# Causal latent attention on eight cores: 17 block pairs a head, the query of each pair chosen per core by an indirect DMA

**Profiler page.** The page is one execution under the profiler, slowest core; times in us unless marked ns, Lnnn a source line. Parts: engine busy times, 40 slices in busy tenths (PEclk is TensorE's granted clock), DMA queues, the critical chain, the costliest instruction groups (busy, mean ns, idle before and its releaser), DMA issues. The chain is left out here.

```text
span 758.1 us, 12059 instructions; the slowest of 8 cores (740.9 to 758.1 us)
## 1 busy us (share of the span) xinstructions
PE 650.5 (86%) x4918; PEld 518.1 (68%) x4918; DVE 331.6 (44%) x629; ACT 213.8 (28%) x401; POOL 182.5 (24%) x211
## 2 busy tenths in 40 slices
PE   2999959977648999899899899997399999899694
PEld 2899949965236777778777678886146767677572
DVE  3655656125315355343653554331321343331695
ACT  4233224125323312222223122232112132313341
POOL 0062792010023333423424233230000000000341
PEclk9999979988859999999999999999599999999898
DMA  7486844159855444444443543300799000000631
GB/s 208 137 231 195 243 145 139 29 199 262 279 181 172 152 140 151 137 164 151 141 151 99 203 152 141 92 26 28 209 313 339 21 1 1 0 15 1 186 148 56
DMA packets 41226, 106.80 MB, mean 141 GB/s; under 512 B 5138, under 2 KB 21074, under 8 KB 38100
## 3 DMA queue, kind: packets, MB, share of 16 engines
q1 hardware_dynamic: 37588, 85.07, 35.7%
q0 software_dynamic: 3584, 20.97, 8.1%
HBM read 93.07 MB, written 12.96 MB: 140 GB/s over the span
## 5 line engine op out<-in xcount | busy, mean ns | idle before, releaser
L158 PE MATMUL pp_ps<-kv_weights_high,pp_xh 128*128 128x512 f32 (+1 forms) x336 | 129.3, 385 | 6.2 <-DVE pp_xl L946 6.2
L159 PE MATMUL pp_ps<-kv_weights_low,pp_xh 128*128 128x512 f32 (+1 forms) x336 | 125.3, 373 | 0.0
L160 PE MATMUL pp_ps<-kv_weights_high,pp_xl 128*128 128x512 f32 (+1 forms) x336 | 124.9, 372 | 0.0
L158 PE MATMUL op_ps<-op_xh,op_wh 128*128 128x258 f32 x272 | 82.3, 303 | 15.2 <-DVE op_xl L324 13.9
L318 DVE TENSOR_TENSOR op_wl<-op_raw,op_wh 128x1024 fp32r<-128x1024 f32 x34 | 50.0, 1471 | 72.7 <-ACT op_wh L276 72.7
L159 PE MATMUL op_ps<-op_xl,op_wh 128*128 128x258 f32 x272 | 78.5, 289 | 0.0
L160 PE MATMUL op_ps<-op_xh,op_wl 128*128 128x258 f32 x272 | 78.4, 288 | 0.0
L158 PEld LDWEIGHTS pp_ps<-kv_weights_high,pp_xh 128*128 128x128 f32 x336 | 65.0, 193 | 17.1 <-DVE pp_xl L946 6.5
L160 PEld LDWEIGHTS pp_ps<-kv_weights_high,pp_xl 128*128 128x128 f32 x336 | 64.6, 192 | 10.6
L159 PEld LDWEIGHTS pp_ps<-kv_weights_low,pp_xh 128*128 128x128 f32 x336 | 64.9, 193 | 9.2
L986 DVE STREAM_TRANSPOSE pp_turned<-pp_nat 128x2048 f32<-128x2048 f32 x16 | 37.0, 2310 | 63.1 <-DMA pp_kp<-cache_kpe,keep_index 63.1
(11 more groups left out here) (295 smaller groups left out, 1074.3 us busy)
## 6 DMA issues: line engine op xcount, KB each, us to landing
op_raw<-w_tiles SPq DMA_DIRECT2D x34, 512.0 KB, 4.9
pp_xr<-x_oth_t SPq DMA_DIRECT2D x14, 512.0 KB, 5.6
pp_rows<-x_oth SPq DMA_DIRECT2D x14, 512.0 KB
qm_raw<-w_kv SPq DMA_DIRECT2D x10, 512.0 KB, 6.9
mg_w_rest<-w_out SPq DMA_DIRECT2D x9, 512.0 KB, 9.8
s_keys<-pp_latent_t SPq DMA_DIRECT2D x14, 192.0 KB, 3.1
mid_w_mem<-w_mem SPq DMA_DIRECT2D x4, 512.0 KB, 5.9
mid_w_mem<-w_mem SPq DMA_DIRECT2D x1, 2048.0 KB, 13.5
```

Source lines behind the costliest of these rows:

```text
L158: pe.matmul(out, high_w, high_x, start=start, stop=False)
L159: pe.matmul(out, high_w, low_x, start=False, stop=False)
L160: return pe.matmul(out, low_w, high_x, start=False, stop=stop)
```

**Timings so far.**

| | us |
|---|---|
| median of 3 runs | 763.5 (762.53 to 767.26) |
| span of the profiled execution, slowest core (4) | 758.1 |
| spans of all cores | 740.9 to 758.1 |
| TensorE busy, of the span | 650.5 (86%) |
| VectorE, ScalarE, GpSimd busy | 331.6, 213.8, 182.5 |

**Task.**

```python
def mla_prompt(q_lat, q_pe, ckv, kpe):
    ...
    def blk(args):
        ql, qp, i = args
        s = jnp.einsum('bqhc,bkc->bhqk', ql, ckv) + jnp.einsum('bqhr,bkr->bhqk', qp, kpe)
        qpos = i * Q_BLOCK + jnp.arange(Q_BLOCK)
        s = jnp.where(kpos[None, :] <= qpos[:, None], s.astype(jnp.float32) * MLA_SCALE, -jnp.inf)
        p = jax.nn.softmax(s, axis=-1).astype(ckv.dtype)
        return jnp.einsum('bhqk,bkc->bqhc', p, ckv)
```

**Patch.** The pairs are arranged so that exactly 17 are computed a head. Key block slot j (0 to 6) belongs on each core to one of its two query blocks only; which one depends on the core. The program stays the same on all cores, so the query of these seven pairs is fetched with an indirect DMA (table `c_pick`) into `picked`, once a head, and each pair has matmuls of its own. Slot 7 is the early block with itself, slots 8 to 16 the late block with nine key blocks, in wide matmuls. Values of slots 0 to 6 are multiplied with a latent block that is there twice, 512 columns, one copy scaled by 1 and the other by 0 (`which`), so that they are added to the right query block; both blocks of a head share one unit and one PSUM bank of accumulators. Row maxima and sums are kept for 9 parts and put together with the table `which`. The queries are stored as `s_q`, in rows that the gather can fetch. The large masks are gone.

```diff
-UNITS = [(u, h) for u in (1, 0) for h in range(HEADS)]
+WIDE = (4, 4, 3, 3, 3)
+AT = (0, 4, 8, 11, 14)
+PAIRS = sum(WIDE)
+MAXIMA = NEAR + 2
...
+    def load_latents(self, sp, t):
+        for u in range(2):
+            sp.dma_start(self.shared[:, :, u, :], t["s_lat"][:, 1:NEAR + 1, :]).then_inc(self.shared_in, 16)
+        sp.dma_start(self.latent[:, 0, :], t["s_lat"][:, 0, :]).then_inc(self.lat_in, 16)
...
@@ sync engine
-                late.load_queries(sp, t, 1)
-                for c in range(BLOCKS // CHUNK):
+                late.load_tables(sp, t)
+                for u in (0, 1):
+                    late.load_queries(sp, t, u)
+                for c in range(CHUNKS):
                     late.load_keys(sp, t, c)
...
                 sp.dma_start(mv_s[:, :, :], t["mem_v_s"]).then_inc(mem_s_in, 16)
+                late.load_latents(sp, t)
                 late.load_rest(sp, t)
...
@@ GpSimd
+                def pick_queries(n):
+                    if n >= 1:
+                        pool.wait_ge(s_ps, CHUNKS * (n - 1) + 2)
+                    for i in range(NEAR):
+                        where = bass.IndirectOffsetOnAxis(ap=late.pick[:, n, i:i + 1], axis=0)
+                        pool.indirect_dma_start(out=late.picked[:, i, :, :].rearrange("p c q -> p (c q)"), out_offset=None,
+                                                in_=t["s_q"].rearrange("u p h c q -> (u p h) (c q)"), in_offset=where).then_inc(late.picked_in, 16)
+
+                def share_latents():
+                    pool.wait_ge(late.shared_in, 32)
+                    pool.wait_ge(late.which_in, 16)
+                    for i in range(NEAR):
+                        last = pool.tensor_tensor(late.shared[:, i, :, :], late.shared[:, i, :, :],
+                                                  late.which[:, 0, :, i:i + 1].to_broadcast([P, 2, KVL]), ALU.mult)
+                    last.then_inc(late.share_ok, 1)
...
+                pool.wait_ge(late.pick_in, 16)
+                pick_queries(0)
+                share_latents()
+                pick_queries(1)
+                pick_queries(2)
                 pool.wait_ge(var_ok, 1)
...
@@ ScalarE, exponential(n)
-                    act.activation(scores[n % 2][:, 0:w, :], scores[n % 2][:, 0:w, :], ACT.Exp, bias=bias[n % 2][:, :], scale=1.0,
-                                   accum_out=total[n % 2][:, :]).then_inc(exp_ok, 1)
+                    for i in range(NEAR + 1):
+                        act.activation(of[:, i, :], of[:, i, :], ACT.Exp, bias=low[:, i:i + 1], scale=1.0, accum_out=sums[:, i:i + 1])
+                    act.activation(of[:, NEAR + 1:, :], of[:, NEAR + 1:, :], ACT.Exp, bias=low[:, NEAR + 1:], scale=1.0,
+                                   accum_out=sums[:, NEAR + 1:]).then_inc(exp_ok, 1)
...
@@ TensorE, product(h, c)
-                    for i in range(3):
-                        q = late.q_lat[:, i, h, rows] if i < 2 else late.q_rot[:, h, rows]
-                        mm = pe.matmul(ps[:, x % SCORE_BANKS, :], q, late.keys[:, i, c * CHUNK:(c + 1) * CHUNK, :].rearrange("p b q -> p (b q)"),
-                                       start=(i == 0), stop=(i == 2))
+                    if c < 2:
+                        pe.wait_ge(late.picked_in, 16 * NEAR * (h + 1))
...
+                        for b in range(CHUNK):
+                            j = AT[c] + b
+                            for i in range(3):
+                                q = late.picked[:, j, i, :] if j < NEAR else late.q[:, 0, h, i, :]
+                                mm = pe.matmul(bank[:, b * P:(b + 1) * P], q, late.keys[:, i, j, :], start=(i == 0), stop=(i == 2))
+                    else:
+                        pe.wait_ge(late.q_in[1], 16)
+                        for i in range(3):
+                            mm = pe.matmul(bank[:, 0:WIDE[c] * P], late.q[:, 1, h, i, :],
+                                           late.keys[:, i, AT[c] - 1:AT[c] - 1 + WIDE[c], :].rearrange("p b q -> p (b q)"), start=(i == 0), stop=(i == 2))
...
@@ TensorE, values(x)
+                    for b in range(WIDE[c]):
+                        j = AT[c] + b
+                        if j < NEAR:
+                            out, of = ps_o, late.shared[:, j, :, :].rearrange("p u c -> p (u c)")
+                        elif j == NEAR:
+                            out, of = ps_o[:, 0:KVL], late.latent[:, 0, :]
+                        else:
+                            out, of = ps_o[:, KVL:], late.latent[:, j - NEAR - 1, :]
+                        mm = pe.matmul(out, probs_t[x % 2][:, b, :], of, start=(j == 0), stop=(j == PAIRS - 1))
...
@@ TensorE, order
-                for n, c in FIRST[0:chunks(0)]:
+                for n, c in FIRST[0:CHUNKS]:
                     product(n, c)
...
-                for n, c in FIRST[chunks(0):]:
+                for n, c in FIRST[CHUNKS:]:
                     product(n, c)
                 turn(0)
```

More of the change, by code:

```diff
@@ L1113, in __init__ @@
         self.keys = r.sb("keys", [P, 3, BLOCKS, P])
[L1114 to L1117, removed]
+        self.latent = r.sb("latent", [P, BLOCKS - NEAR, KVL])
+        self.shared = r.sb("shared", [P, NEAR, 2, KVL])
+        self.masks = r.sb("masks", [P, 3, P])
+        self.none = r.sb("none", [P, 3, P])
+        self.q = r.sb("q", [P, 2, HEADS, 3, P])
+        self.picked = r.sb("picked", [P, NEAR, 3, P])
+        self.pick = r.sb("pick", [P, HEADS, NEAR], I32)
+        self.which = r.sb("which", [P, 3, 2, MAXIMA])
         self.w_uv = r.sb("w_uv", [P, 2, W3])
@@ L1125, in load_queries, with load_tables @@
     def load_queries(self, sp, t, u):
[L1126 to L1131, removed]
+        sp.dma_start(self.q[:, u, :, :, :], t["s_q"][u]).then_inc(self.q_in[u], 16)
+    def load_tables(self, sp, t):
+        sp.dma_start(self.pick[:, :, :], t["c_pick"]).then_inc(self.pick_in, 16)
+        sp.dma_start(self.which[:, :, :, :], t["c_which"]).then_inc(self.which_in, 16)
+        sp.dma_start(self.masks[:, :, :], t["c_masks"]).then_inc(self.mask_in, 16)
@@ L1133, in load_keys, with others, own @@
     def load_keys(self, sp, t, c):
-        first, last = max(c * CHUNK, 1), min((c + 1) * CHUNK, BLOCKS - 1)
-        sp.dma_start(self.keys[:, :, first:last, :], t["s_keys"][:, :, first - 1:last - 1, :]).then_inc(self.key_in[c], 16)
+        def others(at, first, last):
+            sp.dma_start(self.keys[:, :, at:at + last - first, :], t["s_keys"][:, :, first:last, :]).then_inc(self.key_in[c], 16)
+        def own(at, u):
+            sp.dma_start(self.keys[:, :, at, :], t["s_z"][:, T_CKV:T_CKV + 3, u * P:(u + 1) * P]).then_inc(self.key_in[c], 16)
@@ L1137, in load_keys @@
         if c == 0:
[L1138 to L1145, removed]
+            others(0, 0, 4)
@@ new lines, in load_keys @@
+        if c == 1:
+            others(4, 4, NEAR)
+            own(NEAR, 0)
+        if c == 2:
+            own(NEAR + 1, 1)
+            others(NEAR + 2, NEAR, NEAR + 1)
+        if c == 3:
+            others(NEAR + 3, NEAR + 1, NEAR + 4)
+        if c == 4:
+            others(NEAR + 6, NEAR + 4, OTHERS)
+    KEYS = (16, 32, 32, 16, 16)
+    def load_latents(self, sp, t):
+        for u in range(2):
+            sp.dma_start(self.shared[:, :, u, :], t["s_lat"][:, 1:NEAR + 1, :]).then_inc(self.shared_in, 16)
+        sp.dma_start(self.latent[:, 0, :], t["s_lat"][:, 0, :]).then_inc(self.lat_in, 16)
+        sp.dma_start(self.latent[:, 1, :], t["s_lat"][:, BLOCKS - 1, :]).then_inc(self.lat_in, 16)
+        sp.dma_start(self.latent[:, 2:, :], t["s_lat"][:, NEAR + 1:BLOCKS - 1, :]).then_inc(self.lat_in, 16)
@@ L1177, in attention_and_retention @@
         Z_RQ, Z_MQ, Z_RK = 0, HEADS, 2 * HEADS
[L1179 to L1183, removed]
+        scores = [r.sb(f"scores{j}", [P, PAIRS, P]) for j in range(2)]
+        top = [r.sb(f"top{j}", [P, MAXIMA]) for j in range(2)]
+        so_far = [r.sb(f"so_far{j}", [P, 2]) for j in range(2)]
+        bias = [r.sb(f"bias{j}", [P, MAXIMA]) for j in range(2)]
+        total = [r.sb(f"total{j}", [P, MAXIMA]) for j in range(2)]
+        split = r.sb("split", [P, 2, MAXIMA])
+        both = r.sb("both", [P, 2])
+        inv = r.sb("inv", [P, 2])
         probs_t = [r.sb(f"probs_t{j}", [P, CHUNK, P]) for j in range(2)]
[L1185 to L1188, removed]
+        lat_o = r.sb("lat_o", [P, 2, KVL])
+        lat_o_t = r.sb("lat_o_t", [P, 2, 2, P])
+        (s_ps, ch_ok, top_ok, exp_ok, t_ps, t_ok, pv_ps, inv_ok, lat_o_ok, ot_ps, ot_ok, uv_ps, latent_cat_ok) = r.all(
+            "s_ps ch_ok top_ok exp_ok t_ps t_ok pv_ps inv_ok lat_o_ok ot_ps ot_ok uv_ps latent_cat_ok")
         mk = r.sb("mk", [P, HEADS, NMEM])
@@ L1257, in attention_and_retention @@
         ps_lat, ps_uvs = ps_a[:, 0:2 * HEADS], ps_a[:, 2 * HEADS:3 * HEADS]
[L1259 to L1264, removed]
+        CHUNKS = len(WIDE)
+        SLOT = [(h, c) for h in range(HEADS) for c in range(CHUNKS)]
         AHEAD = 2
+        EXP_SLOT = CHUNKS - 1 - AHEAD
         def upcoming(n, c):
```

(114 more changed lines are left out.)

100 lines of the change are left out of this document (56 added, 44 removed).

**Outcome.** Slower: a run takes 2.7% more time than it did.

The changed kernel took 784.9 us (median of 4 runs, 784.11 to 787.02) against 763.0 us for the kernel before in the same comparison: ratio 1.0268, 95% interval 1.0229 to 1.0307. It is 22 us slower, and lies above the range of the prediction (754 to 780 us). The profiled execution took 787.0 us, its slowest core (3) spans 785.2 us.

The account below looks back on a forecast made before the run. The prediction took TensorE, nearly always busy, to bound the attention stage. A saving of 24 us and a stall of 28 us at its start summed to +4 us, giving 767.5 us, range 754 to 780.

Parts of the forecast that it names:

- the added stall: Start of the attention stage: gathering queries moves TensorE's first value product from 568.9 to about 597 us, 28 us later.
- the saving: Attention stage: TensorE work removed in score products and transposes, with fewer handovers between units, 24 us in all.
- its columns are time: Attention stage, 548.5 to about 703 us: TensorE is nearly always busy, so columns taken from it are time.
- score products: Attention stage on TensorE: 16.0 us a head falls to 11.9 us, 16 us less over four heads.
- the last gather: Start of the attention stage: seven gathers for head 1 end being issued near 585 us; the last lands near 590.
- transposes: Attention stage on TensorE: 28 transposes fall away at 0.15 us each, giving 4 us.
- fewer handovers between units: Attention stage: fewer handovers between units counted within the 24 us saved, without a price of their own.
- the split exponentials: Attention stage: exponentials split in nine could add waits of some microseconds a head, named against the faster case.
- The prediction's way to a faster kernel: Stage start: latents some 5 us earlier, gathers overlapping more, stall only 15 us, 754 us; faster by over 1% given 0.2.

**Why the prediction was wrong.**

The main cause of the outcome: at the start of the attention stage TensorE waits for gathered queries. In the changed kernel the time from the entry of the stage to the first value product grew from 33.2 to 71.5 us (medians of the cores), and with the gathers taken out it was 39.3 us and the kernel ran in 757.1 us, 1.4% faster than before instead of 2.7% slower. Behind that start the change did save: 136.2 us became 120.1 us. The prediction had this mechanism; what failed is the size of both terms of its sum: the added stall, put at 28 us, was 38, and the saving, put at 24 us, was 16.

1. That TensorE bounds the stage, and that its columns are time, held. The prediction took 2.66 us for a chunk of four wide pairs, 0.12 us for a pass of 128 columns, and so 11.9 us of score products a head in place of 16.0. The trace of the changed kernel has these chunks on core 4:

```profile
664.85 2.17 PE L1650 MATMUL ar_ps<-late_keys,late_picked 128*128 128x128 f32 x18
666.86 0.83 PE L1650 MATMUL ar_ps<-late_keys,late_q 128*128 128x128 f32 x6
667.53 1.06 PE L1754 MATMUL ar_ps<-late_z 128*128 128x128 f32 x8
...
672.51 2.10 PE L1654 MATMUL ar_ps<-late_keys,late_q 128*128 128x384 f32 x6
674.45 1.05 PE L1758 MATMUL ar_ps<-keep_state,late_z 128*128 128x128 f32 x8
```

   By the starts, 24 narrow passes take 667.53 - 664.85 = 2.68 us, about as much as the wide chunk of before (2.66 us), and three wide pairs 1.94 us: 2 x 2.68 + 3 x 1.94 = 11.2 us a head. Narrow matmuls cost nothing extra here.

2. The mechanism of the loss was named, in the right order: latents land, GpSimd scales them, then it issues seven gathers, then TensorE has two chunks to do. The step that failed is the size of this term. It was put at 28 us; it was 38 us by the medians of the cores and 35.8 us on core 4, from whose trace it was read. On core 4, counted from the entry of the stage (532.9 us before, 530.4 after), the last gather was to land at +57 us and landed at +62.8; the first value product was to start at +64 and started at +71.9. These 8 us are made up of four steps. The latents were ready 3.5 us later than forecast. Scaling (7.1 us) and issuing (8.6 us) took some 2.3 us less than allowed. The last gather took 9.5 us from the end of its issue (583.7) to TensorE's start (593.2), where 5 had been taken without a row that shows it. And from there to the first value product TensorE took 9.1 us, not 7, as it began at half its clock. The largest miss is the last gather's way. The DMA engines were moving 286 to 413 GB/s (share 0.94 to 1.04) until 592 us; that this is why it took so long was not tested by itself.

   The Trainium skill, "DMA: Bandwidth & Descriptors", section "Queues, rings and completion order", says that a DMA engine takes turns between the queues that have work for it, a packet at a time. The trace of the kernel with the gathers of head 1 issued ahead of the scaling agrees in so far as these gathers were in at 582.8 us on core 4, while the other queue's loads went on at 264 to 337 GB/s until 591 us, when the next gathers were issued; how the turns were shared no run here shows.

3. The prediction did not price the gathers ahead of head 0 at all. By the medians of the cores the first score product started 12.4 us after the entry before the change, 21.4 us after it in the changed kernel, and 14.8 us after it without gathers. On core 4 of the changed kernel the index table has to land (GpSimd waits 5.5 us for it), seven issues take 9.4 us, and TensorE waits 12.5 us in all. This wait itself was not on the path to the first value product: TensorE was through with head 0 at 567.5 us, and GpSimd could begin with the scaling only when the latents were in, at 568.0. But these gathers delayed the latents: GpSimd began to scale them 36.7 us after the entry, and 32.1 us after it with no gathers. As far as the two runs show, that is where the late latents of point 2 come from. The reading of core 4 alone also hid 2 us of the 38, since before the change its start was longer than the median (36.0 against 33.2 us).

4. Nearly half of the start's 38 us lay in one line of program order. With the gathers of head 1 issued ahead of the scaling, and nothing else changed, the start went from 71.5 to 54.7 us. On one and the same chip the same edit took the ratio to the kernel before from 1.0280 to 1.0053 (both with one exponential a head), 17 us, or 10 to 25 by the intervals. The kernel without gathers has a start of 39.3 us, 15 us shorter still. By the medians 6.4 us of these lie ahead of the first score product (21.3 against 14.8 us after the entry), and the other 9 behind it, where TensorE waits 9.8 us for the queries of head 1 and without gathers 4.6 us for the latents; the remaining 4 us are not assigned. The start without gathers is still 6 us over that of before: the first score product comes 2.4 us later, and the wait for scaled latents is new; seven chunks ahead of the first value product in place of six cost only 0.5 us by the durations of point 1.

5. The saving was put at 24 us and came out at 16. Of the 24, 16 were for score products, 4 for transposes and 4 for fewer handovers between units; no row gave a price for the last, and no run here shows it. The columns saved more than was counted: with the durations of point 1, the score products behind the first value product fall from 18 x 2.66 to 4 x 2.68 + 9 x 1.94 us, 19.7 us less, and the transposes by another 3 to 4. What the prediction put at nothing is waiting and a slower clock, which took some 7 us back. The longest wait of TensorE behind the first value product, for the memory attention's probabilities, before and after (core 4: total, times, longest):

```profile
PE ar_ps L1684 <- DVE ar_m_probs L1504: 3.0, 2, 2.8
```

```profile
PE ar_ps L1778 <- DVE ar_mk_s L1579: 6.5, 2, 6.0
```

   About half of the 7 us lies here, where ScalarE still works on the exponentials of the last head, nine pieces in 4.4 us: a wait of 6.0 us against 2.8 before, and half clock (0.50) from 696 to 700 us behind it. With one exponential a head this wait was 3.7 us and the whole part 116.5 us in place of 120.1. The prediction named the split exponentials, and left them out of its sum. The rest was not tested, but the traces show where it lies. All waits of TensorE in this part came to 12.3 us against 7.2 before (medians of the cores). Seven of the eight cores also have another stretch of a few us at half clock, on core 4 from 618.5 to 622 us, and four of the eight have it before the change; there these four take 137.0 to 137.2 us for the part and the other four 135.2 to 135.4.

   The Trainium skill, "TensorE: Matmul & The Clock Gate", section "What's actually happening", gives 1.2 GHz for an idle and 2.4 GHz for a busy engine; the trace agrees, with 0.50 granted after the waits of 25.7 and 6.0 us and 1.00 again a few us into the work. The stretch from 618.5 to 622 us follows no wait: TensorE had just done 16 products of one column and four of four columns (614.9 to 617.2 us). Cores that kept the full clock had the same work there, and why it fell on the others no run shows.

6. The prediction's way to a faster kernel, latents that land some 5 us early and gathers that overlap, so that the stall shrinks to 15 us and the time to 754 us, did not come about: the latents came 3.5 us late. Only without any gather was the kernel faster, by 11 us, with a start 6 us longer than before.

So the sum of the prediction was +28 - 24 = +4 us, and what came was +38 - 16 = +22 us. The two errors, 10 and 8 us, went to the same side, and the upper bound, 12.5 us above the forecast, did not allow for that.

**What to carry to other kernels.**

Work that is saved on a busy engine by fetching data at run time can cost more than it gives when the fetch lies at the start of a stage: here index table, issue of every gather and landing beside full queues moved the first score product from 14.8 to 21.4 us behind the stage's entry, the gathers held up the latents by some 5 us, and the work stood again ahead of the second head because one buffer and one engine's program order tied them together. On an engine that issues transfers, put every issue that something waits for ahead of that engine's own arithmetic; here one swapped line was worth 17 of the 22 us that the stage had lost. When a sum is a small difference of two large terms, carry the error of each term into the range.

**What was not expected of the hardware.**

- Matmuls of 128 columns with weights of their own kept pace with wide ones: 24 passes in 2.68 us against 2.66 us for 6 passes of 512 columns, so their weight loads added no time to speak of.
- A gather of 192 KB took between 3.0 and 10.3 us from issue to landing in the changed kernel (core 4), always with the same shape; the median was 5.5 us.
- Nine activations over 8 x 128 and 1152 columns took 4.4 us (688.66 to 693.10 us on core 4, with the reads of their sums); in the kernel before, one over 2048 columns took 2.0 us.
- TensorE ran at half clock (0.50) for some us while its records show it busy (on core 4 from 618.5 to 622 us), on seven of eight cores after the change and on four before; the four were 1.8 us slower behind the first value product than the others (137.1 against 135.3 us).
